# The S5 layer and the SSD time steps are moved beside the input product of a three-block kernel

## The edit

- Input product: order u, xbc, z, and dt's product after its slot 3. S5's matrices are loaded during the slots, its input products follow slots 14 to 17, its inner products slots 18 to 25, its output products slots 33 to 35.
- The scan has real and imaginary parts in the free dimension and half of the groups on each half of the partitions, uses no TensorE, and is cut in pieces that VectorE makes between blocks. Its multiplication tables (powers of the step) are made with the other S5 tables, in an earlier stream. The input and output matrices are used in halves (64 columns, or 64 rows).
- The first convolution tap and the silus of xbc and z move to ScalarE during the slots. Time steps run on VectorE after blocks 2, 4 and 5.
- SSD: the causal mask is a 0/1 factor on the chunk's scores and a minimum with 0 before the exponential; S5's output goes to HBM and back in 64 small DMAs during it. Gate stage: also skip and gelu of S5.
- The S5 gate product is the first product of the last stream; the output product takes the SSD half of its inputs first.
- In all such streams TensorE makes the two passes with the high weights of a whole slot first, and only then waits for the low weights.

```diff
--- before.py
+++ after.py
...
+AB_ORDER = [14, 15, 16, 17, *range(14)]
+REORDERED = {"ab_in": AB_ORDER}
...
-                pe.wait_ge(self.weights_split, s + 1)
+                w_at = lambda m, k: slice(k * g.cols + m * P, k * g.cols + m * P + P)
+                pe.wait_ge(self.weights_rounded, s + 1)
                 if sub == 0:
                     for engine, count in product.needs[b]:
                         pe.wait_ge(self.freed[engine], count)
@@ -629,12 +619,14 @@
                         kx = sub * g.kc + k
                         if b == 0 and m == 0:
                             pe.wait_ge(self.input_split, product.inputs + kx + 1)
-                        w_at = slice(k * g.cols + m * P, k * g.cols + m * P + P)
-                        hi, lo = self.r.weight_hi[:, ahead, w_at], self.r.weight_ring[:, r, w_at]
-                        out = product.out(b, m)
-                        pe.matmul(out, hi, op.hi(kx), start=kx == 0, stop=False)
-                        pe.matmul(out, hi, op.lo(kx), start=False, stop=False)
-                        mm = pe.matmul(out, lo, op.hi(kx), start=False, stop=sub == g.q - 1 and k == g.kc - 1)
+                        hi = self.r.weight_hi[:, ahead, w_at(m, k)]
+                        pe.matmul(product.out(b, m), hi, op.hi(kx), start=kx == 0, stop=False)
+                        pe.matmul(product.out(b, m), hi, op.lo(kx), start=False, stop=False)
+                pe.wait_ge(self.weights_split, s + 1)
+                for m in range(g.mb):
+                    for k in range(g.kc):
+                        lo = self.r.weight_ring[:, r, w_at(m, k)]
+                        mm = pe.matmul(product.out(b, m), lo, op.hi(sub * g.kc + k), start=False, stop=sub == g.q - 1 and k == g.kc - 1)
                 mm.then_inc(self.products_done, 1)
...
+RUNS = 8
+SCAN_STEPS = 1 + 3 * (RUNS - 1) + 3 + 3 * (RUNS - 2) + 3 * (RUNS - 1)
+DT_AT, V_AT, K_AT = 3, 14, 18
+Y_AT = (33, 34, 35, 35)
+SCAN_AT = (0, 0, 0, 0, 0, 0, 0, 0, 0, 2, 2, 3, 4, 3, 3, 3, 0, 0)
...
+        if 4 <= at < 4 + S5_PIECES:
+            j = at - 4
+            sp.dma_start(self.inputs[j], core.s5["inputs"][:, j * S5_PIECE:(j + 1) * S5_PIECE]).then_inc(self.loaded[j], 16)
+        if at in (6, 8, 10, 12):
+            b = (at - 6) // 2
+            sp.wait_ge(core.freed["dve"], self.product.freed[b])
+            sp.dma_start(core.dram["lift"][2 * b * P:(2 * b + 2) * P, :].rearrange("(c p) t -> p c t", p=P),
+                         core.p[:, S5_LIFT + 2 * b:S5_LIFT + 2 * b + 2, :]).then_inc(core.lifted, 16)
+        if at == 13:
+            sp.wait_ge(core.lifted, 16 * 4)
+            by_place = core.dram["lift"].rearrange("(g i) (l n) -> l i g n", i=S5_IN, l=S5_L)
+            for l in range(S5_L):
+                sp.dma_start(self.ul[l * S5_IN:(l + 1) * S5_IN], by_place[l]).then_inc(q["ul"], 16)
...
+    def pe_slot(self, pe, at):
+        acc, q = self.core.acc, self.q
+        if V_AT <= at < V_AT + S5_PIECES // 2:
+            for j in (2 * (at - V_AT), 2 * (at - V_AT) + 1):
+                if j == 0:
+                    pe.wait_ge(q["ul"], 16 * S5_L)
+                pe.wait_ge(self.loaded[j], 16)
+                if j >= 2:
+                    pe.wait_ge(q["v_read"], j - 1)
+                for half in range(2):
+                    for g in range(S5_HALF):
+                        for part in range(2):
+                            n = S5_HALF * half + g
+                            w_at = n * P + part * S5_P
+                            out_at = part * 256 + g * S5_N
+                            ins = pe.matmul(acc[64 * half:64 * half + 64, 6 + j % 2, out_at:out_at + S5_N], self.inputs[j][:, w_at:w_at + S5_P],
+                                            self.ul[:, S5_NB * j + n, :], start=True, stop=True)
+                ins.then_inc(q["v"], 1)
+        if K_AT <= at < K_AT + S5_PIECES:
+            j = at - K_AT
+            pe.wait_ge(self.inner[j], 16)
+            pe.wait_ge(q["v_read"], S5_PIECES)
+            if j:
+                pe.wait_ge(q["k_read"], j)
+            for g in range(S5_NB):
+                ins = pe.matmul(acc[:, 7, g * S5_N:(g + 1) * S5_N], self.inner_of[j][:, g * P:(g + 1) * P], self.ul[:, S5_NB * j + g, :],
+                                start=True, stop=True)
+            ins.then_inc(q["k"], 1)
+        for n in range(S5_PIECES // 2):
+            if Y_AT[n] != at:
+                continue
+            if n == 0:
+                pe.wait_ge(q["step"], SCAN_STEPS)
+                pe.wait_ge(q["k_read"], S5_PIECES)
+            else:
+                pe.wait_ge(q["added"], n)
+            for j in (2 * n, 2 * n + 1):
+                pe.wait_ge(self.outer[j], 64)
+                for g in range(S5_HALF):
+                    out_at = (j % 2) * 256 + g * S5_N
+                    for part in range(2):
+                        w_at = (part * S5_HALF + g) * P
+                        for half in range(2):
+                            lanes = slice(64 * half, 64 * half + 64)
+                            ins = pe.matmul(acc[:, 6 + half, out_at:out_at + S5_N], self.outer_of[j][lanes, w_at:w_at + P],
+                                            self.hp[lanes, part, :, S5_HALF * j + g], start=part == 0, stop=part == 1)
+            ins.then_inc(q["y"], 1)
...
+        def add_product(k, x, target, n, other):
+            mine.then(v.tensor_tensor(spare(n), real(k, n), x, ALU.mult))
+            v.tensor_tensor(target, target, spare(n), ALU.add)
+            mine.then(v.tensor_tensor(other, imag(k, n), x[:, ::-1], ALU.mult))
+            mine.then(v.tensor_tensor(target, target, other, ALU.add))
+
+        dve.wait_ge(q["tables"], 32)
+        mine.then(v.memset(self.hp[:, :, 0, :], 0.0))
+        dve.wait_ge(q["v_read"], S5_PIECES)
+        for k in range(1, RUNS):
+            add_product(1, col(k - 1), col(k), RUNS, carry)
+            yield
+        last = col(RUNS - 1)
+        mine.then(v.tensor_tensor(spare(RUNS), imag(1, RUNS), last[:, ::-1], ALU.mult))
+        mine.then(v.tensor_tensor(carry, real(1, RUNS), last, ALU.mult))
+        mine.then(v.tensor_tensor(carry, carry, spare(RUNS), ALU.add))
+        yield
+        for a in range(1, RUNS - 1):
+            add_product(8, carry[:, :, a - 1:a, :], carry[:, :, a:a + 1, :], 1, spare(1, at=64))
+            if a % 3 == 0:
+                yield
+        dve.wait_ge(q["k_read"], S5_PIECES)
+        ends = carry[:, :, 0:RUNS - 1, :]
+        later = lambda k: runs[:, :, 1:, k, :]
+        v.tensor_tensor(later(0), later(0), ends, ALU.add)
+        for k in range(1, RUNS):
+            add_product(k, ends, later(k), RUNS - 1, spare(RUNS - 1, bank=7))
+            if k < RUNS - 1:
+                yield
...
+        if at == DT_AT:
+            pe.wait_ge(q["split"], 2 * DC)
+            pe.wait_ge(norm.ready, 1)
+            for k in range(DC):
+                for n, (w, x) in enumerate(((self.w_hi(k), op.hi), (self.w_hi(k), op.lo), (self.w_lo[:, k, :], op.hi))):
+                    ins = pe.matmul(acc[:, 6, :], w, x(k), start=(k == 0 and n == 0), stop=(k == DC - 1 and n == 2))
+            ins.then_inc(q["product"], 1)
...
+                if b < AB_X:
+                    norm.dve_apply(dve, 2 * b)
+                    norm.dve_apply(dve, 2 * b + 1).then_inc(layer.q["applied"], 1)
+                if b == 2:
+                    dt_steps = times.dve_steps(dve, norm.rstd)
+                if b in (2, 4, 5):
+                    next(dt_steps, None)
+                if AB_X < b <= AB_Z:
+                    taps(b - 1)
+                for _ in range(SCAN_AT[b]):
+                    next(steps, None)
+                if b == product.blocks - 2:
+                    for _ in steps:
+                        pass
+                    for n in range(2):
+                        layer.dve_add(dve, n)
+            for n in range(2, S5_PIECES // 2):
+                layer.dve_add(dve, n)
...
+                times.pe_slot(pe, at, op, norm)
+                layer.pe_slot(pe, at)
...
+            sp.wait_ge(layer.q["kept"], 16 * S5_PIECES // 2)
+            sp.dma_start(h[:, :, :], core.dram["lift"].rearrange("(c p) t -> p c t", p=P)).then_inc(layer.back, 16)
+            by_place = core.s5["y"].rearrange("(l o) n -> o l n", o=S5_IN)
+            for c in range(DC):
+                for g in range(S5_NB):
+                    at = c * T + g * S5_N
+                    sp.dma_start(p[g * S5_IN:(g + 1) * S5_IN, S5_UL + c, :].rearrange("p (l n) -> p l n", l=S5_L),
+                                 by_place[:, :, at:at + S5_N]).then_inc(layer.back, 16)
...
-                    ins = v.tensor_tensor(mt[:, 4 * b:4 * b + 4, :], h4(acc[:, 4 + b, :]),
-                                          lcs[:, 4 * b:4 * b + 4].unsqueeze(2).to_broadcast([P, 4, P]), ALU.subtract)
-                mine.then(ins)
-                for b in range(4):
```

(115 more changed lines are left out.)

711 lines of the change are left out of this document (340 added, 371 removed).

## What the kernel has to compute

```python
def s5_ssd_layer(h, w_in, ...):
    p = h @ w_in                                  # z (2048), u (1024), xbc (1536), dt (16)
    y_a = s5_mixer(u, ...)                        # 64 groups of 16 channels, 64 complex states each
    y_a = y_a * silu(z[..., :S5_WIDTH])
    y_b = ssd_mixer(xbc, dt, ...)                 # 16 heads, chunks of 128 tokens
    y_b = rmsnorm_3(y_b * silu(z[..., S5_WIDTH:]), ssd_norm_w, SSD_GROUPS)
    return concatenate([y_a, y_b]) @ w_out

# s5_mixer: x[t] = A x[t-1] + B u[t]  (complex, diagonal A), y = Re(C x)
    y = gelu(y + d_skip * u)
    return y * sigmoid(y @ glu_w + glu_b)
# ssd_mixer: conv of 4 taps and silu on xbc; dt = softplus(dt_raw + dt_bias)
    a_cs = cumsum(dt * a)                         # within a chunk
    y_diag = (cm . bm) * exp(a_cs[l] - a_cs[s]) for s <= l, times xs * dt
    states carried from chunk to chunk; y = y_diag + y_off + xs * d_skip
```

## Where the time went without the edit

| what | value |
|---|---|
| time, median of 3 | 3184.68 us |
| the profiled execution, its time | 3184.24 us |
| its span | 3182.5 us |
| TensorE busy | 2900.7 us, 91% |
| VectorE busy | 1455.4 us, 46% |
| ScalarE busy | 969.5 us, 30% |
| GpSimd busy | 1121.8 us, 35% |
| DMA | 279.98 MB, mean 88 GB/s |

### Profiler output for the unedited kernel

One profiled execution on the slowest core, in us unless ns is written; L12 is line 12 of the kernel. 1 busy time (PEld: TensorE's weight loads), 2 busy tenths in 40 slices (PEclk: granted clock), 3 DMA queues, 4 the chain that ended last, 5 costly groups with the idle time before them and its releaser, 6 DMA issues. The chain is left out here.

```text
span 3182.5 us, 38739 instructions
## 1 busy us (share of the span) xinstructions
PE 2900.7 (91%) x16428; PEld 2372.8 (75%) x16428; DVE 1455.4 (46%) x1832; ACT 969.5 (30%) x1280; POOL 1121.8 (35%) x482
## 2 busy tenths in 40 slices
PE   7899998977999999989999999899565788999997
PEld 6788876966888887768888888788444567888785
DVE  4883256443475437645253231473563433333332
ACT  4233232113333323564233332211212033222441
POOL 3334434300444443644444444344200023432342
PEclk9999999986999999999999999999775579999998
DMA  5444222000333322222333233333106233222222
GB/s 182 144 124 138 98 90 73 4 3 25 114 118 119 106 93 86 86 80 80 100 94 98 93 99 97 105 96 100 40 0 133 62 84 96 92 68 67 67 93 73
DMA packets 108873, 279.98 MB, mean 88 GB/s; under 512 B 34448, under 2 KB 43920, under 8 KB 107920
## 3 DMA queue, kind: packets, MB, share of 16 engines
q1 hardware_dynamic: 99488, 275.44, 27.9%
q10 hardware_dynamic: 9216, 2.10, 0.3%
HBM read 256.47 MB, written 23.40 MB: 88 GB/s over the span
## 5 line engine op out<-in xcount | busy, mean ns | idle before, releaser
L437 POOL TENSOR_TENSOR weight_ring_r<-weight_ring,weight_hi_r 128x1024 fp32r<-128x1024 f32 (+2 forms) x412 | 1041.1, 2527 | 1881.7 <-ACT weight_hi_r L430 1881.7
L430 ACT ACTIVATE weight_hi_r<-weight_ring 128x1024 fp32r<-128x1024 f32 (+2 forms) x412 | 448.9, 1090 | 1551.4 <-PE acc L637 1324.3
L635 PE MATMUL acc<-p_r,weight_hi_r 128*128 128x512 f32 x1776 | 699.4, 394 | 22.6 <-POOL weight_ring_r L437 15.5
L637 PE MATMUL acc<-p_r,weight_ring_r 128*128 128x512 f32 x1776 | 694.3, 391 | 0.0
L636 PE MATMUL acc<-p_r,weight_hi_r 128*128 128x512 f32 x1144 | 446.2, 390 | 0.0
L636 PE MATMUL acc<-scr_r,weight_hi_r 128*128 128x512 f32 x1120 | 438.8, 392 | 0.0
L635 PEld LDWEIGHTS acc<-p_r,weight_hi_r 128*128 128x128 f32 x1776 | 335.7, 189 | 95.4 <-POOL weight_ring_r L437 23.8
L637 PEld LDWEIGHTS acc<-p_r,weight_ring_r 128*128 128x128 f32 x1776 | 335.3, 189 | 70.5
L635 PE MATMUL acc<-scr_r,weight_hi_r 128*128 128x512 f32 x832 | 332.8, 400 | 15.6 <-DVE p_r L656 10.4
L637 PE MATMUL acc<-scr_r,weight_ring_r 128*128 128x512 f32 x832 | 325.7, 392 | 0.0
L636 PE MATMUL acc<-h_r,weight_hi_r 128*128 128x512 f32 x696 | 273.2, 393 | 0.0
(11 more groups left out here) (527 smaller groups left out, 3964.6 us busy)
## 6 DMA issues: line engine op xcount, KB each, us to landing
weight_ring<-in_weights SPq DMA_DIRECT2D x372, 512.0 KB, 3.5
weight_ring<-in_weights SPq DMA_DIRECT2D x32, 704.0 KB, 4.0
weight_ring<-in_weights SPq DMA_DIRECT2D x8, 640.0 KB, 3.9
s_inner<-p SPq DMA_DIRECT2D x16, 256.0 KB, 4.4
s_outer<-p SPq DMA_DIRECT2D x16, 256.0 KB, 4.6
s_inputs<-p SPq DMA_DIRECT2D x16, 256.0 KB, 2.6
p<-s_inner SPq DMA_DIRECT2D x8, 512.0 KB, 4.1
scr<-s_outer SPq DMA_DIRECT2D x8, 512.0 KB, 5.6
```

The costliest lines, as they stand in the source:

```text
L430: self.nc.scalar.activation(self.r.weight_hi[:, ahead, 0:width], self.weight_ring[:, r, 0:width], ACT.Copy)\
L437: self.nc.gpsimd.tensor_tensor(rest, raw, hi, ALU.subtract).then_inc(self.weights_split, 1)
L635: pe.matmul(out, hi, op.hi(kx), start=kx == 0, stop=False)
L637: mm = pe.matmul(out, lo, op.hi(kx), start=False, stop=sub == g.q - 1 and k == g.kc - 1)
```

## Forecast, written ahead of the run

TensorE was taken as the bound only while streaming, with serial chains behind it. Removing 205 us and adding 80 nets 125, or 3060 us; later low-weight waits may give 2 more: 3058, 8 in 10 between 3030 and 3090.

## Measured

Faster: a run takes 4.8% less time than it did.

The changed kernel takes 3033.73 us (median of 4 runs, 3031.09 to 3036.74), against 3185.93 us for the kernel before in the same comparison: 0.9524 of its time, 95% interval 0.9513 to 0.9536, or 152 us less. The prediction was 3058 us with a range from 3030 to 3090; the time is inside it, near the lower end.

A forecast was written before the change was run, and what follows sets the result against it.

The forecast's parts named there:

- the chain bound it, not TensorE's work: Around the change, TensorE is the bound only while it streams (busy 199 of 202 us in the input product); stages behind are chains.
- 180 us of chain: Behind the input product: 30 us of time steps and 150 us of S5, all removed from the end's path.
- 150 us of S5: Behind the input product: 34 us of input products, 62 us of scan and 54 us of outputs, removed from the path.
- the price of S5's matmuls in the stream: Added to the input stream: 27 us inner and outer products, 13 for halved outer matrices, 20 for input products; together 60 us.
- the join with the output product: Between S5 gate product and output product: no term given; of the gate product's 69 us, 21 go.
- the masks: In SSD: the shorter mask work may give 4 us.
- the loads of u in front of the weights: In the stream: small loads that bring u back queue ahead of weights, costing 10 us of waiting.
- room on VectorE: Beside the input stream: some 90 scan operations take 45 to 75 us, where VectorE idles 89 us.
- The feared slower kernel: In the stream: late scan, taps and reads, and S5's matrices delaying weights, add over 200 us, near 3200 us; slower: 0.03.

## Afterwards

### Why the prediction was right, and which terms were off

**The main cause.** The kernel became 152 us faster because the layer's serial chain, from the first matmul of the input product to the first of the output product, shrank from 604 to 456 us (2035.3 to 2639.4 before, 2034.2 to 2489.9 after). Two causes of like size make it up. Place: with S5's products and scan and the SSD time steps put back behind the stream of weight slots, in their new form, the kernel took 3100.0 us, so running them beside the slots is worth 66 us; 50 of those are the inner products, the scan and the outputs (3083.4 us with these three alone put back). Form and preparation: the 86 us that remain. By the traces of the kernel before and of this serial one, 83 us of them are: inner products taken out of the output stage and row halves at work together (22 us), input products in column halves at the stream's clock, their matrices already loaded (17 us), the gate stage with skip and gelu inside it (14 us), a scan without TensorE (10 us), an output product whose inputs are split beside the gate product (10 us; putting the splits back alone took 3044.2 us, 10.5 more), and the SSD chunks (8 us). Part of this second sum is overlap too: the silus of z and the loads of S5's matrices stay beside the slots in the serial kernel, the inner products run beside its scan. 7.4 of the 14 us are TensorE's wait for ScalarE in the gate stage, 13.0 us before and 5.6 after, since the silus are made ahead.

**Right: the chain bound it, not TensorE's work.** The prediction took TensorE as the bound only while it streams, and S5 and the time steps as 180 us of chain. All 180 us left, and the stream had to take up only the matmuls: gate stage, S5 and gate product went from 251.7 to 78.5 us, the stream with the time steps grew by 33.2.

**Right for this kernel, too broad as a reason: that the gain lies in overlap.** The sum removed 150 us of S5 because it moves beside the stream. The same chain in its new form, but still serial, takes 99 us from the first input product to the last output (2265.8 to 2365.3), against 144.6 us in the kernel before (2424.5 to 2569.1). Part of what the sum booked under place belongs to form. The total was the same either way, since the whole chain left the path, so the error didn't show in the time.

**Off: the price of S5's matmuls in the stream.** Predicted 60 us, measured 45.8: 13.6 for the input products (within the 13 to 27 foreseen, taken as 20), 15.1 for the inner ones, 17.0 for the outputs instead of the 27 that stand in the sum.
**Off: the join with the output product, left out.** The sum ended at 2631 us, where the gate product ends, and didn't count the 8.5 us that TensorE then waited for split inputs, nor the matmuls at half clock after it. The join is worth 10 us: with the splits put back behind the gate product the kernel took 10.5 us more. The stretch of gate stage, S5 and gate product gave 173 us where the sum had 166.

**Near: the masks.** Predicted 4 us. The SSD stretch shrank by 8.3 us for four chunks, but only 3.1 us of that are TensorE's waits for the factors that the mask goes into (20.4 us before, 17.3 after). 1.9 us are a shorter wait for ScalarE's silu at the start of the gate stage; of the rest, 1.5 us are shorter waits for small copies, and the last few were not traced to a cause.

**Right: the loads of u in front of the weights.** Predicted 10 us of waiting, measured one wait of 8.2 us and some matmuls at half clock after it. In other kernels with the same loads the wait was 7.3 to 13.2 us.

**Right: room on VectorE.** Predicted 45 to 75 us for the scan beside the stream; its groups sum to 64 us there, against 45 us when it ran alone behind the stream. The feared slower kernel, with banks freed too late, didn't come: no TensorE wait for a block read is among the waits. Beside GpSimd a multiplication of two SBUF tiles takes 1261 ns in the mean, and 700 ns alone, while an addition with one operand in an accumulator bank keeps 653. The Trainium skill, "SBUF — State Buffer", section "Summary: rules for kernel authors", says that of a VectorE operation with two SBUF inputs and a GpSimd one that reads SBUF the one that issues second waits until the first has finished. The trace agrees: a multiplication that began at 2213.76 us, 0.4 us into an operation of GpSimd that ended at 2215.74, took 2.54 us and ended at 2216.30; an addition with an operand in a bank that began at 2191.70, while GpSimd worked from 2191.53 to 2193.93, took 0.69 us.

Added up, the measured difference beyond the prediction (spans, 151.4 against a forecast of 127) is 12 us in the stream, 7 us in the stretch of gate and S5, 4 us in SSD and 1 us elsewhere. All of it lies on the faster side, so no two errors hid each other.

**Open.** The gains of S5's form, the gate stage and the SSD chunks (22, 17, 14, 10 and 8 us) are read from two traces and were not undone one at a time; nor were the silus and the loads put back behind the slots, so how much of the 152 us is overlap of any kind is not known. Taking the three passes in the old order cost 9.6 us, with runs from 3038.8 to 3050.0 us, so its share is uncertain. Whether the extra waits between 20 and 300 us come from the larger S5 tables was not tried alone.

### What to carry to other kernels

Before crediting a large gain to overlap, run the new code serially: here that split 152 us into 66 for the place of S5 and the time steps and 86 for form and preparation. Then ask what the serial kernel still overlaps, since that hides in the second number. What is worth hiding beside a full TensorE stream is a chain that waits or computes on another engine (50 us of scan); matmuls that follow the stream at once, at its clock, gain little by being moved into it. Count the sum to where the next stream runs at full pace, not to where the last one ends, and order matmuls over half of the rows so that neighbours lie in different halves.

### What the runs showed of the hardware that was not expected

- Two fp32 matmuls over 64 rows in different row halves run together: at half clock 64 records in 7.1 us, against 11.3 us one half after the other.
- The granted clock fell to between 0.82 and 0.68 in stretches in which TensorE was busy throughout, once the output matmuls used one row half at a time (means over 7 to 9 us); with alternating halves it stayed at 1.00 there. The weight slots of 128-row matmuls between them took 7.4 and 7.9 us instead of 5.5. So TensorE can be busy by the profile and still lose clock.
- The input products with 64 columns took 13.6 us for 256 records at full clock (53 ns each). Uncut, with 128 columns, they took 27.6 us for 128 records at half clock (215 ns each). Half of the columns cost half at the same clock, so cutting these matrices in two column halves cost nothing.
